# Weight splits moved into the norm loop, two waits moved earlier, and FFN start-up work moved to GpSimd

**Trace summary.** How to read it: one execution, slowest core, us unless ns; L and a number is a source line. 1 busy time by engine, 2 the same in 40 slices (tenths; PEclk the granted TensorE clock), 3 DMA queues, 4 the chain that set the end, 5 groups by cost and what they waited for, 6 DMA issues and landing times. The chain is left out here.

```text
span 3456.0 us, 68794 instructions
## 1 busy us (share of the span) xinstructions
PE 3219.1 (93%) x28367; PEld 2958.1 (86%) x28367; DVE 1959.3 (57%) x2521; ACT 1222.8 (35%) x1832; POOL 528.8 (15%) x638
## 2 busy tenths in 40 slices
PE   7999999899879998788889969999999999999997
PEld 7999999888667887544459969999999999999997
DVE  4434442233276664256542287777777777777776
ACT  5333332133246553144322153333333333333333
POOL 3212120044433332553000000000000000000000
PEclk8999999999989997889989989999999999999999
DMA  6344333465564440754332312333333323323332
GB/s 199 110 123 126 107 115 108 132 182 138 102 231 191 188 194 20 205 138 104 108 141 86 97 50 92 104 104 98 104 98 98 104 92 104 104 92 104 104 98 93
DMA packets 485588, 413.92 MB, mean 120 GB/s; under 512 B 122226, under 2 KB 436816, under 8 KB 480696
## 3 DMA queue, kind: packets, MB, share of 16 engines
q1 hardware_dynamic: 465672, 294.06, 29.6%
q0 software_dynamic: 19152, 116.10, 9.4%
q10 hardware_dynamic: 512, 0.00, 0.0%
HBM read 373.39 MB, written 64.01 MB: 127 GB/s over the span
## 5 line engine op out<-in xcount | busy, mean ns | idle before, releaser
L2758 PE MATMUL d_ps<-f_t_hi,f_w_hi 128*128 128x260 f32 x2464 | 699.2, 284 | 30.7 <-DVE f_t_lo_r L3030 28.4
L2759 PE MATMUL d_ps<-f_t_lo_r,f_w_hi 128*128 128x260 f32 x2464 | 698.0, 283 | 0.0
L2758 PEld LDWEIGHTS d_ps<-f_t_hi,f_w_hi 128*128 128x128 f32 x2464 | 466.0, 189 | 31.8 <-issue 29.2
L2759 PEld LDWEIGHTS d_ps<-f_t_lo_r,f_w_hi 128*128 128x128 f32 x2464 | 466.3, 189 | 0.0
L2777 PE MATMUL d_ps<-f_hid_r,f_w_hi 128*128 128x260 f32 x2816 | 457.5, 283 | 0.0
L2820 ACT CAST f_w_hi<-f_raw 128x1024 fp32r<-128x1024 f32 x242 | 254.0, 1049 | 501.6 <-PE d_ps L2777 268.9
L2760 PE MATMUL d_ps<-f_t_hi,f_raw_r 128*128 128x260 f32 x1408 | 398.1, 283 | 0.0
L2777 PEld LDWEIGHTS d_ps<-f_hid_r,f_w_hi 128*128 128x128 f32 x2816 | 388.6, 189 | 0.0
L2901 DVE TENSOR_TENSOR f_raw_r<-f_raw,f_w_hi 128x1024 fp32r<-128x1024 f32 x242 | 295.9, 1223 | 49.8 <-ACT f_w_hi L2820 49.8
L53 PE MATMUL p_ps<-xh,p_w_hi 128*128 128x260 f32 (+1 forms) x1504 | 313.0, 290 | 6.1 <-PEq L116 6.1
L55 PE MATMUL p_ps<-xl,p_w_hi 128*128 128x260 f32 (+1 forms) x1504 | 308.1, 287 | 0.0
(11 more groups left out here) (489 smaller groups left out, 5731.5 us busy)
## 6 DMA issues: line engine op xcount, KB each, us to landing
p_w<-in_w_in SPq DMA_DIRECT2D x46, 1024.0 KB, 5.5
f_raw<-in_w_gate SPq DMA_DIRECT2D x88, 512.0 KB, 3.8
f_raw<-in_w_up SPq DMA_DIRECT2D x88, 512.0 KB, 3.8
f_raw<-in_w_down SPq DMA_DIRECT2D x66, 512.0 KB, 3.5
wo_raw<-in_w_o SPq DMA_DIRECT2D x16, 1024.0 KB, 5.4
f_sums<-in_w_down SPq DMA_DIRECT2D x22, 512.0 KB, 3.6
rk_chunks<-p_outb POOLq DMA_DIRECT2D x8, 1280.0 KB, 5.8
s_cur<-rk_chunks SPq DMA_DIRECT2D x8, 1280.0 KB, 7.1
```

The source lines that it names most:

```text
L2758: pe.matmul(out, w, xh, start=(m < 4 and k == 0), stop=False, skip_group_check=True)
L2759: pe.matmul(out, w, xl, start=False, stop=False, skip_group_check=True)
```

**Starting point.**

| | us |
|---|---|
| median of 3 runs | 3458.76 (3457.66 to 3463.76) |
| the profiled execution's own time | 3457.66 |
| its span | 3456.0 |
| TensorE busy | 3219.1 (93%) |
| VectorE busy | 1959.3 (57%) |
| ScalarE busy | 1222.8 (35%) |
| GpSimd busy | 528.8 (15%) |
| mean granted TensorE clock | 0.959 |
| first product of the input projection starts | 48.69 |
| first product of the RWKV chunks starts | 669.44 |
| store of the prompt's final state: issue ends, next stage begins | 931.2, 935.1 |
| first two blocks of FFN products start | 2013.08, 2029.01 |

**Computes.**

```python
def rms_norm(x, g):
    y = xf * lax.rsqrt(jnp.mean(xf * xf, axis=-1, keepdims=True) + RMS_EPS)
    return y * g
...
def token_mix_prompt(xn, lw):
    proj = xn @ lw['w_in']
    xr = token_shift(proj[..., :R_COLS], zeros, lw['mu'])
    rwkv_out, wkv_fin = rwkv7_mix(xr, zeros, lw)
    ...
    mix = jnp.concatenate([rwkv_out, nsa_out], axis=-1) @ lw['w_o']
def token_mix_sample(xn, ..., shift, ...):
    proj = xn @ lw['w_in']
    prev = shift @ lw['w_in'][:, :R_COLS]
    ...
def channel_mix(x, lw):
    h = rms_norm(x, lw['g_ffn'])
    return x + (jax.nn.silu(h @ lw['w_gate']) * (h @ lw['w_up'])) @ lw['w_down']
```

**Modification.** Norm stage: the splits of the first two weight tiles move to an earlier place in the loops of ScalarE (after tiles 2 and 3) and VectorE (after tiles 3 and 4; the second tile's low part was made in the next stage), and the sixth tile of rows goes through a copy on VectorE before it is transposed. Chunk stage: TensorE waits for the zeroed buffer before the first chunk's products, and the wait for the state's store moves from the next stage to the end of this one. FFN: GpSimd also makes S3 and S4 of the first part and multiplies one block of activations (A12) by the inverse root.

```diff
--- before.py
+++ after.py
@@ -139,14 +139,22 @@
                 def scale(i):
                     n = tiles[i][2]
                     x = rows[0:n, i % 3, :]
-                    dve.wait_ge(root_ready, i + 1)
-                    step(dve.reciprocal(stat[0:n, i, 3:4], stat[0:n, i, 2:3]))
+                    if i < 5:
+                        dve.wait_ge(root_ready, i + 1)
+                        step(dve.reciprocal(stat[0:n, i, 3:4], stat[0:n, i, 2:3]))
+                    else:
+                        dve.wait_ge(loaded[i % 3], 16 * (i // 3 + 1))
                     if i == 0:
                         dve.wait_ge(gain_in, 16)
                     if i >= 2:
                         dve.wait_ge(turned, 4 * (i - 1))
-                    dve.scalar_tensor_tensor(out=xnr[0:n, i % 2, :], in0=x, scalar=stat[0:n, i, 3:4],
-                                             in1=gain[0:n, :], op0=ALU.mult, op1=ALU.mult).then_inc(xn_ready, 1)
+                    if i == 5:
+                        dve.wait_ge(stored_prompt, 16)
+                    if i < 5:
+                        dve.scalar_tensor_tensor(out=xnr[0:n, i % 2, :], in0=x, scalar=stat[0:n, i, 3:4],
+                                                 in1=gain[0:n, :], op0=ALU.mult, op1=ALU.mult).then_inc(xn_ready, 1)
+                    else:
+                        dve.tensor_copy(xnr[0:n, i % 2, :], x).then_inc(xn_ready, 1)
 
                 mean_square(0)
                 scale(0)
@@ -154,12 +162,13 @@
                     if i + 1 < 5:
                         mean_square(i + 1)
                     for q in range(4):
-                        if q == 2 and i + 1 < 5:
+                        if q == 2 and i + 1 < NT:
                             scale(i + 1)
                         dve.wait_ge(hi_ready, 4 * i + q + 1)
                         dve.tensor_tensor(g.xl[:, 4 * q:4 * q + 4, c:c + n], by_tile(q, n),
                                           g.xh[:, 4 * q:4 * q + 4, c:c + n].bitcast(F32), ALU.subtract).then_inc(copied, 1)
-                    for u in ((0,) if i == len(tiles) - 1 else ()):
+                    if i in (3, 4):
+                        u = i - 3
                         dve.wait_ge(g.w_high, u + 1)
                         dve.tensor_tensor(g.w_lo[:, u], g.w_raw[:, u], g.w_hi[:, u].bitcast(F32), ALU.subtract).then_inc(g.w_low, 1)
 
@@ -191,8 +200,8 @@
                     for q in range(4):
                         act.wait_ge(turned, 4 * i + q + 1)
                         act.copy(g.xh[:, 4 * q:4 * q + 4, c:c + n], by_tile(q, n)).then_inc(hi_ready, 1)
-                    if i >= len(tiles) - 2:
-                        u = i - (len(tiles) - 2)
+                    if i in (2, 3):
+                        u = i - 2
                         act.wait_ge(g.w_loaded[u], 16)
                         act.copy(g.w_hi[:, u], g.w_raw[:, u]).then_inc(g.w_high, 1)
 
@@ -209,16 +218,13 @@
                                 last = pe.transpose(ps[:, 4 + q, k * P:k * P + n],
                                                     rows[0:n, i % 3, (4 * q + k) * P:(4 * q + k + 1) * P], g.ident[0:n, 0:n])
                             last.then_inc(x_turned, 1)
-                        pe.wait_ge(xn_ready, i + 1)
-                    else:
-                        pe.wait_ge(loaded[i % 3], 16 * (i // 3 + 1))
-                    src = xnr[0:n, i % 2] if i < 5 else rows[0:n, i % 3]
+                    pe.wait_ge(xn_ready, i + 1)
                     for q in range(4):
                         if i >= 1:
                             pe.wait_ge(copied, 4 * (i - 1) + q + 1)
                         for k in range(4):
                             last = pe.transpose(ps[:, q, k * P:k * P + n],
-                                                src[:, (4 * q + k) * P:(4 * q + k + 1) * P], g.ident[0:n, 0:n])
+                                                xnr[0:n, i % 2, (4 * q + k) * P:(4 * q + k + 1) * P], g.ident[0:n, 0:n])
                         last.then_inc(turned, 1)
 
             @block.gpsimd
@@ -591,7 +597,6 @@
 
                 step(dve.memset(reset[:], 1.0))
                 step(dve.memset(reset[:, :, 0:1], 0.0))
-                low(1)
                 dve.wait_ge(vec_turned, 1)
                 dve.tensor_copy(vec[:], ps[:, 4, 0:NV]).then_inc(vec_ready, 1)
                 dve.wait_ge(vec_ready, 1)
@@ -974,13 +979,12 @@
                                          start=True, stop=True)
                     last.then_inc(dep_done, 1)
 
+                pe.wait_ge(uv_zeroed, 1)
                 for c in range(CH + 1):
                     new, old = c < CH, c >= 1
                     if new:
                         gram(c)
                         turn_rows(c, 0, 1)
-                    if c == 1:
-                        pe.wait_ge(uv_zeroed, 1)
                     if old:
                         up(c - 1)
                     if new:
@@ -1158,7 +1162,7 @@
                 pool.wait_ge(state_copied, 1)
                 pool.dma_start(g.new_wkv_prompt.rearrange("h i j -> i h j"),
                                srow[:].rearrange("p q (a j) -> p (q a) j", a=2)).then_inc(state_out, 16)
-                g.state_out = state_out
+                pool.wait_ge(state_out, 16)
 
 
 def stage_rwkv_post(nc, g):
@@ -1221,7 +1225,6 @@
                     step(pool.affine_select(out=v, in_=v, compare_op=ALU.is_ge, fill=0.0, base=0, pattern=[[sign, H], [0, C]],
                                             channel_multiplier=-sign))
                 pool.wait_ge(idx_ready, 1)
-                pool.wait_ge(g.state_out, 16)
                 compress_load(pool, g, 0, 0, 1)
 
             @block.tensor
@@ -2649,6 +2652,7 @@
             "var_ready", "root_ready", "rstd_ready", "scaled", "normed", "t_made"))
         first = sb("first", [P, 8], F32)
         th_done, tl_done = sem("th_done"), sem("tl_done")
+        b21_made = sem("b21_made")
         p1_kept, u2_made, u4_made, c22_made, c12_made, c21_made = (sem(n) for n in (
             "p1_kept", "u2_made", "u4_made", "c22_made", "c12_made", "c21_made"))
         silu_done, gate_freed, hid_made, hid_split, hid_ready = (sem(n) for n in (
@@ -2723,13 +2727,21 @@
 
             @block.gpsimd
             def _(pool):
-                a11, a21, a22 = (weights_f(n) for n in (A11, S3, A22))
+                a11, a12, a21, a22 = (weights_f(n) for n in (A11, A12, S3, A22))
                 wait_loaded(pool, 0, S3)
                 wait_loaded(pool, 0, A22)
                 pool.tensor_tensor(weights_f(S1), a21, a22, ALU.add).then_inc(added, 1)
                 wait_loaded(pool, 0, A11)
                 pool.wait_ge(added, 1)
                 pool.tensor_tensor(weights_f(S2), weights_f(S1), a11, ALU.subtract).then_inc(added, 1)
+                pool.tensor_tensor(weights_f(S3), a11, a21, ALU.subtract).then_inc(added, 1)
+                wait_loaded(pool, 0, A12)
+                pool.wait_ge(added, 2)
+                pool.tensor_tensor(weights_f(S4), a12, weights_f(S2), ALU.subtract).then_inc(added, 1)
+                pool.wait_ge(scaled, 4)
+                pool.wait_ge(rstd_ready, 2)
+                pool.tensor_tensor(t_f[:, A12], t_f[:, A12], rstd[:, 0].unsqueeze(1).to_broadcast([P, KH, HC]),
+                                   ALU.mult).then_inc(b21_made, 1)
                 clear_old(pool, g)
 
             @block.tensor
@@ -2856,7 +2868,7 @@
                         if q and m < 2:
                             quarters(i, q - 1, m + PC)
                         if isinstance(i, int) and i == 0 and 1 <= n <= 4:
-                            t_high(*((S1, t_made, 1), (A12, normed, 4), (S4, normed, 3), (A22, t_made, 4))[n - 1])
+                            t_high(*((S1, t_made, 1), (A12, b21_made, 1), (S4, normed, 3), (A22, t_made, 4))[n - 1])
                         if not last or n + 2 < W:
                             high(*later(i, n + 2))
                         if q < 2:
@@ -2888,7 +2900,7 @@
                 quarter(A12, 1, 0)
                 t_high(S2, t_made, 2)
                 t_high(S3, t_made, 3)
-                act.wait_ge(normed, 4)
+                act.wait_ge(b21_made, 1)
                 part(0, False)
                 with act.Fori(1, PARTS - 1) as i:
                     part(i, False)
@@ -3033,8 +3045,7 @@
                     return t_f[:, m]
 
                 scale(t(A11), 0, 1)
-                dve.wait_ge(added, 2)
-                add(0, 0, S3)
+                dve.wait_ge(added, 3)
                 low(0, 0)
                 scale(b12, 1, 2)
                 dve.wait_ge(normed, 2)
@@ -3045,10 +3056,9 @@
                 dve.wait_ge(t_made, 1)
                 dve.tensor_tensor(t(S2), t(S4), t(S1), ALU.subtract).then_inc(t_made, 1)
                 dve.tensor_tensor(t(S3), t(S4), b12, ALU.subtract).then_inc(t_made, 1)
-                add(0, 0, S4)
+                dve.wait_ge(added, 4)
                 low(0, 1)
-                scale(t(A12), 0, 4)
```

(2 more changed lines are left out.)

**Estimate beforehand.** TensorE was not the limit where the change acts, waiting at three stage openings; VectorE bounded the FFN's opening. 9.5 + 2.2 + 0.3 - 3.9 = +8.1 on 3458.8, about 3466.7; predicted 3466.5 us, 8 times in 10 between 3460 and 3474.

**After the run.** The edit cost 0.61% of the run time.

The changed kernel took 3485.42 us (median of 4 runs, 3475.49 to 3487.52) against 3458.21 of the kernel before, a ratio of 1.0061 with a 95% interval of 1.0043 to 1.0081: slower, by 0.6%. Ratios are given as they stand on record, with their intervals, and are not the quotients of the medians: here that quotient is 1.0079, and all 10 executions of the changed kernel on record have a median of 3481.1. A second comparison, 7 runs of the changed kernel against 12 of the kernel before, gave 1.0049 (1.0031 to 1.0067), which is 17 us on 3464.03 (10.7 to 23.2). The profiled execution of the changed kernel took 3481.15 us, its span is 3479.5 us and its mean granted clock 0.954.

What follows compares the result with a forecast made beforehand.

Steps and rivals of the forecast that it cites:

- eleven terms behind 38.2: Norm stage: work of the last three tiles after the first weight load, from weight cast 1.9 to last small ones 0.5, ending about 58.1.
- Norm stage: Opening norm stage: ScalarE waits for the first weight load until 38.2; stage ends about 58.1 instead of 48.39, estimated +9.5 us.
- The strongest way to a smaller loss: Norm stage: first weight load some 4 us sooner, stage costs only 5, sum +3.6, 3462.4; within 0.2% given 0.41.
- Zeroed buffer: Chunk stage opening: TensorE's first products stand behind the memset ending at 671.64 instead of starting at 669.44, +2.2 us.
- State store: Chunk stage end: wait moves ahead of an end already 3.9 us after the store's issue, +0.3 us.
- FFN: FFN opening: two adds of 1.22 and one scaling of 2.32 leave VectorE, minus about 0.9 of new waits, -3.9 us.

**Why the prediction was wrong.**

The measured outcome is a loss of about 17 us (ratio 1.0049, 1.0031 to 1.0067, in the larger comparison; 1.0061, 1.0043 to 1.0081, in the first). Its main cause is the norm stage, +8.45 us: ScalarE now waits 7.00 us for the first weight tile's load in the middle of its loop, and the last tiles of rows queue up behind it. The FFN's opening adds 3.6, the zeroed buffer 2.3 and the state's store 0.9; together 15.3 us. In two profiled executions of the changed kernel the parts of the span that hold these four places were 15.2 and 15.3 us longer than before. The prediction had +8.1 us, 3466.5, and a range up to 3474. Two slips in its sums decide nothing: its eleven terms behind 38.2 lead to 58.0 and not 58.1, and 8.1 on 3458.8 is 3466.9 and not 3466.7.

- **Norm stage: right, a little high.** The prediction reckoned that the weight load lands at 38.2 and that everything of the last tiles hangs on it, and gave +9.5. The load landed at 37.8, and the first product of the next stage started at 57.14 instead of 48.69, +8.45. It counted the copy of the sixth tile among small things; alone that copy, ahead of which VectorE then waits 4.08 us for an earlier store, moved the start by 1.9 us, 50.56 against 48.69. That the wait for the load makes most of the rest is read from the timeline, where the fifth tile's scaling is 8.87 us later, the wait of 7.00 and a cast of 1.90; no run takes the wait alone away. The strongest way to a smaller loss was a load 4 us sooner; it came 0.4 sooner.
- **Zeroed buffer: right.** +2.2 forecast, +2.3 measured: the first products stand behind a memset of 1.76 us.
- **State store: right in kind, under-sized.** +0.3 forecast because the stage's end seemed to wait for the store anyway; +0.9 measured (5.6 us from issue to the next stage instead of 4.75).
- **FFN: the step that failed, with the wrong sign.** The prediction took 4.8 us of work from VectorE, gave it to GpSimd, let the two run side by side at the rates that each has alone, and had the second block of products 3.9 us earlier. A price for their overlap stood nowhere in it. It came 3.6 us later, 7.5 us from the forecast. VectorE's instructions with two inputs in SBUF (the on-chip memory) and GpSimd's that read SBUF took turns, the later one being held until the earlier was done: a scaling of 2.32 us took 3.98 and 6.74, a subtraction of 1.22 took 3.38. With four additions of 2.35 us on GpSimd that nobody needed, and VectorE's work left as it was, the second block started 8.0 us later (40.96 us after the stage's opening instead of 32.94), exactly the sum by which four VectorE instructions grew. In the changed kernel VectorE saved 4.8 us of its own work and was held up by more: 1.66, 2.16 and 4.42 us on the three stretched instructions, 8.2 in all. That is 3.5 net (8.24 less 4.76), against 3.6 measured.
- **Why the stretch that the prediction read did not show it, and another did.** In the kernel before, at the opening of the FFN, GpSimd's second sum, from 1998.65 to 2001.00, runs beside VectorE's two reciprocals, and neither is stretched; they still take 3.41 us in the changed kernel, with the same sum beside them. A reciprocal has one input. No two-input instruction of VectorE met a GpSimd one in that stretch. GpSimd's rate of 2.35 us, off which the prediction priced the moved work, was thus measured without a partner. The collision stands elsewhere in the same trace: in the input projection VectorE's subtraction of 128x2048 takes 3.31 us behind a GpSimd product and 2.29 without, and a GpSimd product of 128x512 that comes behind VectorE's takes 3.34 us, eight times out of eight, where its neighbour takes 1.27. The Trainium skill, SBUF — State Buffer, section "Who interferes with whom", says that a VectorE instruction with two SBUF inputs contends with a GpSimd instruction that reads SBUF, that one with at most one such input outside the two-port modes does not, and that the ports that the two engines share are an exclusive lock. This case's traces agree: 6.74 us with the partner, 2.32 without, 3.41 for the two reciprocals in both kernels.
- **The remainder.** With the measured +3.6 for the FFN in place of -3.9 the sum would have been 9.5 + 2.2 + 0.3 + 3.6 = +15.6. That lies within the larger comparison's 10.7 to 23.2, but it makes 3474.4, just above the range, and so the failed step accounts for 7.5 of the 19 us between the forecast and the measured 3485.42. Most of the others are not of the change. The stages that it leaves alone took 8.3 us more in the profiled execution of the changed kernel than in that of the kernel before, 1950.9 against 1942.6, but only 3.8 more in a second execution of the same changed kernel, 1946.4. Kernels that are the same as the one before up to the FFN took 3.2 and 11.9 us more in these stages. The profiled execution of the kernel before was the quickest of eight there, and its median of 3458.76, on which the forecast stood, was near the low end: in the later comparisons the kernel before had a median of 3464. The granted clock goes with it: 0.961 with 3453.51 us, 0.957 with 3465.53, for one and the same kernel. The totals of the parts alone came to 0.07%, 0.17% and -0.01%, each uncertain by 0.11 to 0.17%, too coarse to check the 15.3 us; the traces do that.

**What to carry to other kernels.**

Before moving an elementwise instruction from VectorE to GpSimd, look at what VectorE does in that stretch: if its instructions read two operands from SBUF, the two engines take turns here, and as GpSimd's take twice as long (2.35 us against 1.22 for 128x1024), the move cost more than it saved. To see whether that happens, compare the durations of one instruction over the whole trace, beside a busy GpSimd and without (3.31 and 2.29 us), and not only in the stretch that is to change. Splitting a prefetched tile earlier in a loop puts the prefetch's landing time into the loop: compare that time (38 us here) with when the engine would reach the wait (31 us) and with what stands behind it. And where a stage's cost is a few us in 3460, read it off the stage in the trace, since a stage with unchanged code differed by 8.8 us between two executions; profile the same kernel twice, too, and see which differences come back.

**What the runs showed of the hardware that was not expected.**

- VectorE and GpSimd took turns instruction by instruction: behind a GpSimd addition that began 0.55 us earlier (2012.96 and 2013.51), a VectorE instruction of 2.32 us took 3.97, and the second GpSimd addition waited in turn, so that two additions of 2.35 took 6.73.
- At the same place of the same code TensorE was granted a mean clock of 0.63 over 22.8 us in one execution and 1.00 in another. The clock stood at 0.50 for some 17 us, from 786 to 803, though TensorE was busy for most of them; by the estimate from these figures this is most of the 8.8 us by which the chunk stage was longer. In the 6 us up to the fall TensorE had been idle for 2.5, against 1.7 in the execution where the clock stayed; whether that is what lets it fall no run shows.
